# Inverse roots by an integer seed and Newton steps on VectorE, sigmoids through Tanh, and the masked maximum of attention in one pass per head, in a two-layer hybrid trunk with gathered experts

## The edit

The root becomes wholly VectorE's: a first value from the bits of the number (half the integer, subtracted from a constant), then three steps of three operations. ScalarE's part of the root goes, with its semaphores. The four sigmoids take Tanh of half the argument on ScalarE, and then one operation by 0.5 and 0.5 in place of addition and reciprocal. The mask is added and the maximum taken in one instruction per head. The hunks left out drop the semaphores and `eps_col`, drop the calls on ScalarE, change the arguments of `rsqrt` in the other callers, put Tanh for Exp in `conv_exp`, `gate_softplus` and `swish` alike, and 0.5, 0.5 for the addition and reciprocal in `gated`.

```diff
@@ -43,6 +43,10 @@
 SLOTS = PH * TOPK
 EXPERTS = KEYS * KEYS
 EPS = 1e-6
+
+
+
+ROOT_SEED = float(0x5F3759DF - 3 * 2 ** 23 - 2 ** 31)
 LOWEST = -3.4028234663852886e38
 
 A0, A1 = 0, QR + KVR + ROPE
@@ -90,8 +94,8 @@
 RING = 8
 LAPS = SLOTS // (2 * RING)
 LATE_LINKS = 23
-DVE_LINKS = 136
-ACT_LINKS = 7
+DVE_LINKS = 170
+ACT_LINKS = 1
 
 
 PER_LAP = 2 * RING // GROUP
@@ -107,17 +111,17 @@
     "dve.glu dve.r1e pe.A1",
     "dve.r1f act.hand1 act.A dve.conv0",
     "pe.Q dve.lat act.lat act.Q pe.lat dve.conv1 dve.conv2",
-    "dve.bconv act.bconv dve.qk act.qk pe.B0",
+    "dve.bconv act.bconv dve.qk pe.B0",
     "pool.late pe.B1 pe.qkT dve.mask dve.conv3",
     "act.B act.qkT dve.bgate act.bgate pe.S dve.conv4 dve.bin",
     "dve.max act.exp pe.C0 dve.conv5",
     "pe.PV act.PT",
     "pe.bqk act.bqk dve.oA pe.C1 dve.rows act.rows dve.conv6",
     "act.C dve.vn0 pe.cols",
-    "dve.decay act.decay act.vn pe.scores dve.conv7 dve.vn",
+    "dve.decay act.decay pe.scores dve.conv7 dve.vn",
     "dve.weigh pe.num pe.sg pe.ydT",
     "dve.hidden",
-    "dve.swish0 act.late dve.sg",
+    "dve.swish0 dve.sg",
     "dve.swish1 act.swish dve.gateb dve.swish2",
     "pe.mixT act.mixT pe.out0",
     "pe.out1",
...
@@ -562,17 +561,6 @@
                 ins.then_inc(act_link, 1)
                 act.wait_ge(act_link, nth(u, ACT_LINKS, links[0]))
 
-            def rsqrt(u, k, a, b):
-                act.wait_ge(var_ready[k], nth(u, 1, 1))
-                link(u, sc.activation(rs[:, a:b], var[:, a:b], ACT.Ln))
-                sc.activation(rs[:, a:b], rs[:, a:b], ACT.Exp, scale=-0.5).then_inc(rs_ready[k], 1)
-
-            def rsqrt_of_mean(u, k, i, at, b):
-
-                act.wait_ge(ms_ready[k], nth(u, 1, 1))
-                link(u, sc.activation(rs[:, at:b], ms[:, i:i + b - at], ACT.Ln, bias=eps_col[:, 0:1]))
-                sc.activation(rs[:, at:b], rs[:, at:b], ACT.Exp, scale=-0.5).then_inc(rs_ready[k], 1)
-
             def evac_xT1(u):
 
                 act.wait_ge(pcol_in, nth(u // BLOCKS, 16, 16))
@@ -603,13 +591,10 @@
                 act.wait_ge(h_ready, nth(u, 1, 1))
                 sc.activation(xT[:, :], h[:, :], ACT.Square, scale=float(D ** -0.5),
                               accum_out=ms[:, 0:1]).then_inc(ms_ready["norm1"], 1)
-                if u is 0:
-                    act.wait_ge(ident_ready, 1)
-                rsqrt_of_mean(u, "norm1", 0, 0, 1)
 
             def exp_d(u):
                 act.wait_ge(chunk_done, nth(u, NW, AFTER_D))
-                sc.activation(ebd[:, :], bank(0, 256, 512), ACT.Exp, scale=-1.0).then_inc(ebd_ready, 1)
+                sc.activation(ebd[:, :], bank(0, 256, 512), ACT.Tanh, scale=0.5).then_inc(ebd_ready, 1)
 
             def latents(u):
                 act.wait_ge(chunk_done, nth(u, NW, AFTER_A))
...
@@ -677,11 +657,11 @@
 
             def conv_exp(u):
                 act.wait_ge(yb_ready, nth(u, 1, 1))
-                sc.activation(eb[:, :], yb[:, :], ACT.Exp, scale=-1.0).then_inc(eb_ready, 1)
+                sc.activation(eb[:, :], yb[:, :], ACT.Tanh, scale=0.5).then_inc(eb_ready, 1)
 
             def gate_softplus(u):
                 act.wait_ge(pB_ready, nth(u, 1, 1))
-                sc.activation(exo[:, :], pB[:, GW:2 * GW], ACT.Exp, scale=-1.0)
+                sc.activation(exo[:, :], pB[:, GW:2 * GW], ACT.Tanh, scale=0.5)
                 act.wait_ge(negz_ready, nth(u, 1, 1))
                 link(u, sc.activation(gl[:, 24:28], gl[:, 16:20], ACT.Exp))
                 sc.activation(gl[:, 28:32], gl[:, 24:28], ACT.Ln, bias=one_col[:, 0:1]).then_inc(softplus_ready, 1)
...
@@ -1052,19 +1031,18 @@
 
                 dve.sem_inc(dve_hold, 1)
 
-            def rsqrt(u, k, a, b):
-
-                dve.wait_ge(rs_ready[k], nth(u, 1, 1))
+            def rsqrt(u, a, b):
+
                 v, r, t = var[:, a:b], rs[:, a:b], rt[:, a:b]
-                link(u, V_.tensor_tensor(t, r, r, ALU.mult))
-                link(u, V_.tensor_tensor(t, t, v, ALU.mult))
-                link(u, V_.tensor_scalar(t, t, -0.5, 1.5, ALU.mult, ALU.add))
-                link(u, V_.tensor_tensor(r, r, t, ALU.mult))
+                link(u, V_.tensor_scalar(r.bitcast(I32), v.bitcast(I32), -0.5, ROOT_SEED, ALU.mult, ALU.add))
+                for scale in (64.0, 16.0, 4.0):
+                    link(u, V_.tensor_tensor(t, r, r, ALU.mult))
+                    link(u, V_.scalar_tensor_tensor(t, t, scale, v, ALU.mult, ALU.mult))
+                    link(u, V_.scalar_tensor_tensor(r, t, 3.0, r, ALU.subtract, ALU.mult))
 
             def sigmoid_mul(u, dst, e, other):
 
-                link(u, V_.tensor_scalar(e, e, 1.0, None, ALU.add))
-                link(u, V_.reciprocal(e, e))
+                link(u, V_.tensor_scalar(e, e, 0.5, 0.5, ALU.mult, ALU.add))
                 return V_.tensor_tensor(dst, other, e, ALU.mult)
 
             def heads(ap, n=HEADS):
...
@@ -1153,7 +1130,7 @@
                 kr = pA[:, QR + KVR:A1]
                 V_.tensor_copy(heads(qk[:, :], 8)[:, HEADS:8, NOPE:],
                                kr.unsqueeze(1).to_broadcast([P, HEADS, ROPE]))
-                rsqrt(u, "latents", 1, 3)
+                rsqrt(u, 1, 3)
                 V_.tensor_scalar(lat[:, 0:QR], pA[:, 0:QR], rs[:, 1:2], None, ALU.mult)
                 V_.tensor_scalar(lat[:, QR:], pA[:, QR:QR + KVR], rs[:, 2:3], None, ALU.mult) \
                     .then_inc(lat_ready, 1)
@@ -1163,8 +1140,8 @@
                 q3 = heads(qk[:, :], 8)
                 link(u, V_.tensor_tensor(qk_sq[:, :], qk[:, :], qk[:, :], ALU.mult))
                 link(u, V_.tensor_reduce(rt[:, 3:11], heads(qk_sq[:, :], 8), AX.X, ALU.add))
-                V_.tensor_scalar(var[:, 3:11], rt[:, 3:11], 1.0 / QK, EPS, ALU.mult, ALU.add).then_inc(var_ready["qk"], 1)
-                rsqrt(u, "qk", 3, 11)
+                link(u, V_.tensor_scalar(var[:, 3:11], rt[:, 3:11], 1.0 / QK, EPS, ALU.mult, ALU.add))
+                rsqrt(u, 3, 11)
                 link(u, V_.tensor_tensor(q3, q3, over(rs[:, 3:11], 8, QK), ALU.mult))
                 q4 = qk[:, :].rearrange("p (g h d) -> p g h d", g=2, h=HEADS)
                 g4 = row("qkg").rearrange("p (g d) -> p g d", g=2).unsqueeze(2).to_broadcast([P, 2, HEADS, QK])
@@ -1182,10 +1159,12 @@
 
             def scores(u):
                 dve.wait_ge(S_ps, nth(u, 1, 1))
-                b3 = heads(big[:, :])
-                link(u, V_.tensor_tensor(b3, ps[:, 2 * 512:6 * 512].rearrange("p (h t) -> p h t", h=HEADS),
-                                         mask[:, :].unsqueeze(1).to_broadcast([P, HEADS, SEQ]), ALU.add))
-                link(u, V_.tensor_reduce(mx[:, :], b3, AX.X, ALU.max))
+                hold()
+                for hd in range(HEADS):
+                    last = V_.tensor_tensor_reduce(out=big[:, hd * SEQ:(hd + 1) * SEQ], in0=bank(2 + hd), in1=mask[:, :],
+                                                   scale=1.0, scalar=LOWEST, op0=ALU.add, op1=ALU.max,
+                                                   accum_out=mx[:, hd:hd + 1])
+                link(u, last)
                 V_.tensor_scalar(mx[:, :], mx[:, :], -float(QK ** -0.5), None, ALU.mult).then_inc(mx_ready, 1)
 
             def attended(u):
...
@@ -1352,11 +1331,10 @@
                     last = V_.bn_aggr(mv[:, hd * 2:(hd + 1) * 2], bn[:, hd * 6:(hd + 1) * 6])
                 link(u, last)
                 m3 = mv[:, :].rearrange("p (h d) -> p h d", h=HEADS)
-                V_.tensor_scalar(var[:, 15:19].unsqueeze(2), m3[:, :, 1:2], EPS, None, ALU.add) \
-                    .then_inc(var_ready["late"], 1)
+                link(u, V_.tensor_scalar(var[:, 15:19].unsqueeze(2), m3[:, :, 1:2], EPS, None, ALU.add))
 
             def conv_norm(u):
-                rsqrt(u, "late", 11, 19)
+                rsqrt(u, 11, 19)
                 for hd in range(HEADS):
                     last = V_.tensor_scalar(yt[:, hd * HD:(hd + 1) * HD], bank(5, hd * HD, (hd + 1) * HD),
                                             mv[:, 2 * hd:2 * hd + 1], rs[:, 15 + hd:16 + hd], ALU.subtract, ALU.mult)
...
```

More of the change, by code:

```diff
@@ L179, in build @@
         one_col = sb("one_col", [P, 1])
-        eps_col = sb("eps_col", [P, 1])
         pos_i = sb("pos_i", [P, BLOCKS], I32)
@@ L302, in build @@
         h_ready = sem("h_ready")
-        uses = ("norm1", "latents", "qk", "late", "spatial", "norm2")
         ms_ready = {n: sem(f"ms_{n}") for n in ("norm1", "latents", "norm2")}
-        var_ready = {n: sem(f"var_{n}") for n in ("qk", "late", "spatial")}
-        rs_ready = {n: sem(f"rs_{n}") for n in uses}
         xn_ready = sem("xn_ready")
@@ L491, in _ @@
         def _(pool):
-            nc.gpsimd.memset(eps_col[:, :], EPS)
             nc.gpsimd.memset(ident[:, :], 0.0).then_inc(ident_clear, 1)
@@ L638, in latents_out @@
             def latents_out(u):
-                rsqrt_of_mean(u, "latents", 1, 1, 3)
                 act.wait_ge(latT_ps, nth(u, 1, 1))
@@ L653, in latents_out @@
```

(22 more changed lines are left out.)

## What the kernel has to compute

```python
def rmsnorm(x, g):
    xf = x.astype(jnp.float32)
    y = xf * lax.rsqrt(jnp.mean(xf * xf, axis=-1, keepdims=True) + EPS)
    return (y * g.astype(jnp.float32)).astype(x.dtype)

# reference(), for each of the 2 layers:
        hn = rmsnorm(x, norm1_g[l])
        proj = hn @ w_in[l]
        ...
        out_a = mla_mixer(...)             # q, k, latents: rmsnorm; 4 heads, causal softmax
        out_b = mlstm_mixer(...)           # silu(conv), sigmoid(xo) * rmsnorm(h)
        out_c = spatial_gating_mixer(...)  # layernorm(gelu(xv))
        out_d = conv_module_mixer(...)     # xa * sigmoid(xb), 31 taps, layernorm, silu
        mix = jnp.concatenate([out_a, out_b, out_c, out_d], axis=-1)
        x = x + mix @ w_out[l]
        x = x + peer_ffn(rmsnorm(x, norm2_g[l]), ...)

# mla_mixer, one block of 128 queries
        sc = jnp.einsum('bhqd,bhkd->bhqk', qi, k).astype(jnp.float32) * scale
        sc = jnp.where(key_pos[None, :] <= qpos[:, None], sc, -jnp.inf)
        p = jax.nn.softmax(sc, axis=-1).astype(v.dtype)

# peer_ffn, one block of 128 tokens: 8 heads x top 16 = 128 experts of 16384 per token
        a = jnp.einsum('tkd,td->tk', u_emb[eb], xb).astype(jnp.float32)
        act = (jax.nn.gelu(a) * gb).astype(xb.dtype)
        return jnp.einsum('tk,tkd->td', act, v_emb[eb])
```

## Baseline

| | before |
|---|---|
| time, median of 3 | 3301.26 us (3298.12 to 3301.7) |
| span of the profiled execution | 3308.5 us |
| PE busy | 2706.4 us (82%) |
| DVE busy | 2241.5 us (68%), 5537 instructions |
| ACT busy | 1453.2 us (44%), 3989 instructions |
| POOL busy | 1289.6 us (39%) |
| gathers, share of 16 DMA engines | 81.3% |
| other loads, share of 16 DMA engines | 10.2% |
| HBM traffic | 366 GB/s over the span |
| chain that ended last | PE 38%, DVE 28%, ACT 10%, issue 10%, DMA 9%, POOL 4% |

### Its profile

One profiled execution on the slowest core, in us unless ns is written; L12 is line 12 of the kernel. 1 busy time (PEld: TensorE's weight loads), 2 busy tenths in 40 slices (PEclk: granted clock), 3 DMA queues, 4 the chain that ended last, 5 costly groups with the idle time before them and its releaser, 6 DMA issues.

```text
span 3308.5 us, 36328 instructions
## 1 busy us (share of the span) xinstructions
PE 2706.4 (82%) x9136; PEld 1479.6 (45%) x9136; DVE 2241.5 (68%) x5537; ACT 1453.2 (44%) x3989; POOL 1289.6 (39%) x1328
## 2 busy tenths in 40 slices
PE   6658888798877988679897898878988888987777
PEld 5534444454534545345453454444544444543222
DVE  5398755977469774687648875588755887568444
ACT  4235533455443553345434463344543355333333
POOL 1033434334433344333443334433443334444665
PEclk8779999899989989799998999988999889998999
DMA  5279999899999999999998999989999899999998
GB/s 222 83 295 375 395 408 374 362 366 385 400 368 370 368 380 390 378 368 378 393 411 336 369 389 401 397 335 366 387 412 383 336 367 388 404 351 366 422 422 374
DMA packets 170336, 1213.59 MB, mean 367 GB/s; under 512 B 20592, under 2 KB 20592, under 8 KB 24688
## 3 DMA queue, kind: packets, MB, share of 16 engines
q0 software_dynamic: 147456, 1073.81, 81.3%
q1 hardware_dynamic: 22640, 137.15, 10.2%
HBM read 1208.78 MB, written 2.10 MB: 366 GB/s over the span
## 4 chain that ended last, share of the span: by engine, by line
PE 38%; DVE 28%; ACT 10%; issue 10%; DMA 9%; POOL 4%; DVEq 0%; POOLq 0%; ACTq 0%; SPq 0%
PE acc L1007 26%; DMA ring<-uv,idxb 9%; DVE ring L1516 9%; PE ps L811 5%; POOL ring L537 4%; PE ps L803 3%; DVE arena L1423 3%; DVE arena L1416 2%; ACT diag L757 2%; DVE big L1429 1%; DVE big L1478 1%; DVE arena L1480 1%; DVE big L1476 1%; ACT acts L751 1%; DVE xn L1067 1%
## 5 line engine op out<-in xcount | busy, mean ns | idle before, releaser
L1007 PE MATMUL acc<-ring,diag 128*128 128x512 f32 x4096 | 1988.4, 639 | 437.4 <-ACT diag L757 437.3
L537 POOL DMA_INDIRECT ring<-uv,idxb x1024 | 1198.5, 1170 | 1774.3 <-PE acc L1007 1551.4
L1516 DVE CUSTOM_DVE_ANT_0 ring<-xp,ring 128x1024 f32<-128x1024 f32 x1024 | 1218.3, 1223 | 643.4 <-DMA ring<-uv,idxb 630.6
L1007 PEld LDWEIGHTS acc<-ring,diag 128*128 128x128 f32 x4096 | 810.4, 204 | 1518.0 <-issue 883.8
L749 ACT ACTIVATE gel<-dots 128x1 f32<-128x1 f32 x1024 | 204.1, 199 | 867.2 <-DVE dots L1516 833.3
L757 ACT ACTIVATE diag<-ident,acts 128x128 f32<-128x128 f32 x1024 | 411.4, 402 | 150.8 <-PE acc L1007 45.7
L751 ACT ACTIVATE acts<-gel,gates 128x1 f32<-128x1 f32 x1024 | 301.7, 295 | 43.0
L803 PE MATMUL ps<-wr,xT 128*128 128x256 f32 (+3 forms) x1536 | 296.9, 347 | 8.1 <-ACT xT L589 6.4
L803 PEld LDWEIGHTS ps<-wr,xT 128*128 128x128 f32 x1536 | 258.3, 192 | 59.8 <-issue 31.2
L529 POOL COPY idxb<-eidx 128x4 int32<-128x4 int32 (+1 forms) x256 | 82.2, 321 | 222.2 <-DVE eidx L1505 174.4
L811 PEld LDWEIGHTS ps<-xT,wr 128*128 128x128 f32 x1280 | 152.5, 197 | 23.6 <-issue 13.8
(11 more groups left out here) (269 smaller groups left out, 1681.0 us busy)
## 6 DMA issues: line engine op xcount, KB each, us to landing
wr<-w_all SPq DMA_DIRECT2D x96, 1024.0 KB, 9.0
ring<-uv,idxb POOLq DMA_INDIRECT x1024, 10.2
wr<-w_all SPq DMA_DIRECT2D x8, 1056.0 KB, 12.8
wr<-w_all SPq DMA_DIRECT2D x16, 512.0 KB, 7.9
wr<-w_all SPq DMA_DIRECT2D x8, 640.0 KB, 8.2
kept<-w_all SPq DMA_DIRECT2D x4, 1024.0 KB, 27.7
pmat<-mats SPq DMA_DIRECT2D x2, 1408.0 KB, 15.7
prow<-rows SPq DMA_DIRECT2D x2, 1252.0 KB, 12.3
```

What stands on the lines that cost most here:

```text
L537: nc.gpsimd.indirect_dma_start(out=ring[:, s * 2 * D:(s + 1) * 2 * D], out_offset=None, in_=uv[:, :], in_offset=bass.IndirectOffsetOnAxis( ...
L1007: last = T.matmul(acc[:, n * 512:(n + 1) * 512], diag[:, d * P:(d + 1) * P], ring[:, a:a + 512], start=False, stop=False, skip_group_check ...
L1516: V_.tensor_tensor_reduce(out=u_row, in0=xp[:, :], in1=u_row, scale=1.0, scalar=0.0, op0=ALU.mult, op1=ALU.add, accum_out=dots[:, s:s + 1] ...
```

## Forecast, written ahead of the run

Bound by a loop of gather, VectorE dot product, ScalarE gelu and TensorE matmul, paced by transfers or VectorE according to stretch. VectorE about 100 us shorter, half counted: 50 us off, with the gelu reloads, gives 3250 us, range 3195 to 3295.

## Timing with the edit

The kernel now needs 3.0% less time.

| | before | after |
|---|---|---|
| time, median | 3301.48 us (4 runs) | 3202.07 us (3193.53 to 3209.45, 4 runs) |
| ratio | | 0.9701, 95% interval 0.9687 to 0.9715 |
| span of the profiled execution | 3308.5 us | 3207.7 us |
| DVE busy | 2241.5 us | 2226.8 us |
| ACT busy | 1453.2 us | 1249.6 us |

A forecast was written before the change was run, and what follows sets the result against it.

The forecast's parts named there:

- What VectorE loses and gains: On VectorE: 84.6 us root wait, 56 us reciprocals, 14 us masked maximum gone; 46 to 58 us root operations added; net about 100.
- half of it is taken back by the transfers: Over the whole kernel, about half of VectorE's 100 us counts as time, 50 us, resting on three stretches.
- ScalarE's loads count mostly through VectorE's wait: ScalarE loses 96 table loads, 123 us, and some gelu reloads, mostly the same delay that VectorE's wait already counts.
- The way to the slower side: ScalarE's loads hidden, transfers swallow shorter sigmoids: up to 58 us added against 40 saved, about 3320 us; slower, chance 0.08.

## Review

### Why the prediction was right in direction and half too small in size

**The main cause.** The kernel went from 3301.48 to 3202.07 us, ratio 0.9701 (0.9687 to 0.9715), for two reasons. About 70 of the 99 us come from VectorE, which does the mixers' pieces and the dot products of the gathered rows in one fixed order and had less to get through: with the reciprocals of the sigmoids alone put back into the new kernel (61 us of VectorE's work, not one table load more) it was 1.70% or 56 us slower, and the old kernel with the masked maximum alone changed took 3286.86 us, 12 to 13 us less. About 29 us come from ScalarE's table loads, nearly all of it at norm2, the norm between the mixers and the expert routing, where they kept TensorE from its next matmuls: with Ln and Exp of every root put back on ScalarE and read by nobody, the new kernel was 0.88% or 29 us slower, 21 to 37 by the intervals.

**What VectorE loses and gains: right.** The prediction counted 84.6 us of waits, 56 us of reciprocals and 14 us of masked maximum against 46 to 58 us of longer roots, net about 100 us. The trace after shows no wait left ahead of the roots, ten operations of 0.165 us in each, and 0.69 us for a head's maximum. VectorE's line is 99.3 us shorter, 14.7 us of busy time and 84.6 us of waiting. That the time fell by as much is a coincidence, since about 29 us of it came by another way.

**That half of it is taken back by the transfers: wrong.** The prediction took 50 of the 100 us, from one stretch with the DMA engines 99% busy and two at 86 to 87%. For a single stretch the thought holds: the stretch of one block from the mLSTM rows to the norm2 addition, with the DMA engines at 98%, took 118.80 us before and 118.36 after. But the factor of one half for the whole kernel had no row behind it. The put-back reciprocals measured about 0.9 (56 of 61 us), and the added root operations, doubled, more than 1 (66 us for 57). From the query-key root to the scores one block went from 39.95 to 33.65 us while its rate rose from 320 to 419 GB/s. The transfers do take something back: VectorE's wait for gathered rows grew by 18.7 us with the sigmoids alone changed and by 11.8 us with the maximum alone, it fell by 23.7 us with the roots alone and by 20.0 us with the reciprocals put back, and in the whole change it went from 630.6 to 636.2 us. With about 70 us in place of 50, this step made up about 20 of the 48 us by which the forecast was too slow.

**That ScalarE's loads count mostly through VectorE's wait: wrong, and this made up the other 29 us.** The prediction gave them no price of their own. At norm2 three loads of 1.283 us stood between the sum of squares and the first gelu; in one block TensorE stood idle for 4.09 us before the change and 1.20 after, and its next 16 matmuls took 9.99 us at a granted clock of 0.71, where 16 took 7.03 a moment earlier. In that block VectorE did not wait for ScalarE's root, which was there at 1676.51 us while VectorE came to it at 1681.10. From the start of norm2 to TensorE's transposes, seven blocks took 122.4 us in all before, 94.7 after, and 119.7 with Ln and Exp put back. The other 130 us of the put-back loads, of 159, were hidden.

**Where the roots' own part went.** The old kernel with the roots alone changed took 3265.57 us, 0.94% or 31 us less, which is what ScalarE's loads at norm2 account for by themselves (their stretch took 94.4 us there). So on VectorE the roots brought next to nothing: the 84.6 us of waits that went were worth about as much as the added operations cost, and the doubling of those measured 66 us. The old waits then counted about 0.8 of their length. That is found by subtraction; no run took the waits away alone.

**The way to the slower side.** The prediction feared 58 us of added root operations against swallowed sigmoids. The first half is real: doubling the added root operations cost 66 us. The second is not: the old kernel with the sigmoids alone changed took 3235.79 us, 1.89% or 62 us less, the largest of the three parts. The loads were not all hidden either.

**Two loads for one root.** Each root by Ln and Exp cost ScalarE two table loads before the change, at both lines in each of 24 executions (L567 and L568, L573 and L574). The page "ScalarE: Activation LUTs" of the Trainium skill, section "Table sets: the hidden batching unit", puts exp and ln into one set, so that Ln followed by Exp would need one load. The trace of before disagrees, with two loads for every root, and the measurement decides. The section "What ACT_TABLE_LOAD costs" of the same page of the Trainium skill gives about 1283 ns for the load and about 1380 ns more of drain. This trace agrees with the first number, and shows no such gap: at norm2 of one block the load began at 1673.40 us, 0.01 us after the instruction before it ended, and the Ln followed at 1674.70 us, 0.02 us after the load.

### What to carry to other kernels

Where an engine works through side work and a ring's work in one order, count most of each microsecond of work saved in its line (here 56 us for 61), and look at its wait for the transfers over the whole kernel before taking a discount: one stretch with full DMA engines says nothing for the others. Count waits on another engine apart; here they seem to have been worth less. And look separately at what that other engine's own work holds up on a third one: here three table loads ahead of a gelu cost TensorE its idle time and then its clock, some 29 us in all. That a sum agrees with the measured time does not show its terms: VectorE's 99.3 us agreed with the kernel's 99.4, and only putting the work back piece by piece showed two causes. Long chains of tiny dependent operations are not small change: 288 of 0.164 us cost 66 us.

### What the runs showed of the hardware

- Tanh ran between calls of Gelu_apprx_tanh almost without table loads: its four lines have 1 load in 32 executions after, where Exp in the same places had 29. That did not save as many loads as it seems: with the sigmoids alone changed 21 of 259 went, since other exponentials that had followed those ones without a load, seven at each of two lines, now needed one.
- A VectorE operation on one column takes 0.16 us and one on eight columns 0.17 us. A reciprocal of 128 columns takes 0.953 us and 256 take 1.753.
- A stop of TensorE of 4.09 us was followed by 16 matmuls in 9.99 us at a granted clock of 0.71, between its two levels of 2.4 GHz (1.00) and 1.2 GHz (0.50); after stops of 1.20 and 0.50 us the clock stayed at 1.00.
